# Gate and up projections by one-level Strassen block products, FFN tiles in three parts

**Profile.** One profiled execution on the slowest core, in us unless ns is written; L12 is line 12 of the kernel. 1 busy time (PEld: TensorE's weight loads), 2 busy tenths in 40 slices (PEclk: granted clock), 3 DMA queues, 4 the chain that ended last, 5 costly groups with the idle time before them and its releaser, 6 DMA issues. The chain is left out here.

```text
span 2285.3 us, 43475 instructions
## 1 busy us (share of the span) xinstructions
PE 2200.2 (96%) x17965; PEld 2103.6 (92%) x17965; DVE 1096.7 (48%) x1281; ACT 752.6 (33%) x1012; POOL 171.3 (7%) x169
## 2 busy tenths in 40 slices
PE   7999999979998999999999999999999899999998
PEld 7999999967776999999999999999875899999998
DVE  4444433368885444443345444433535644443344
ACT  4222222446663422222234222222212532222223
POOL 2000001010000100000102010001123100000100
PEclk9999999989998999999999999999999999999999
DMA  3333333435663333333223333332654223333322
GB/s 116 90 89 89 101 92 91 148 102 185 222 222 116 98 92 92 92 102 89 86 78 98 108 116 108 103 91 81 169 162 129 68 86 90 91 92 107 88 71 84
DMA packets 378699, 247.65 MB, mean 108 GB/s; under 512 B 8250, under 2 KB 362202, under 8 KB 378616
## 3 DMA queue, kind: packets, MB, share of 16 engines
q1 hardware_dynamic: 365944, 227.44, 33.0%
q0 software_dynamic: 3968, 14.79, 2.6%
q10 hardware_dynamic: 8704, 4.26, 0.7%
HBM read 232.92 MB, written 13.53 MB: 108 GB/s over the span
## 5 line engine op out<-in xcount | busy, mean ns | idle before, releaser
L255 PE MATMUL ps<-h_hi,w_hi 128*128 128x260 f32 x3712 | 757.6, 285 | 13.8 <-DVE w_lo L244 9.3
L255 PE MATMUL ps<-h_hi,w_lo 128*128 128x260 f32 x3712 | 750.3, 284 | 0.0
L255 PE MATMUL ps<-h_lo,w_hi 128*128 128x260 f32 x3712 | 748.8, 283 | 0.0
L240 ACT ACTIVATE w_hi<-w_raw 128x1024 fp32r<-128x1024 f32 (+1 forms) x314 | 353.8, 1127 | 1104.3 <-PE ps L255 1076.5
L255 PEld LDWEIGHTS ps<-h_hi,w_hi 128*128 128x128 f32 x3712 | 575.7, 189 | 26.5 <-issue 11.1
L255 PEld LDWEIGHTS ps<-h_hi,w_lo 128*128 128x128 f32 x3712 | 574.6, 189 | 0.0
L255 PEld LDWEIGHTS ps<-h_lo,w_hi 128*128 128x128 f32 x3712 | 573.5, 189 | 0.0
L244 DVE TENSOR_TENSOR w_lo<-w_raw,w_hi 128x1024 fp32r<-128x1024 f32 (+1 forms) x316 | 418.9, 1326 | 270.8 <-ACT w_hi L240 270.4
L255 PE MATMUL ps<-a_hi,w_hi 128*128 128x260 f32 x1408 | 283.7, 283 | 0.0
L255 PE MATMUL ps<-a_hi,w_lo 128*128 128x260 f32 x1408 | 283.1, 282 | 0.0
L255 PE MATMUL ps<-a_lo,w_hi 128*128 128x260 f32 x1408 | 282.5, 282 | 0.0
(11 more groups left out here) (235 smaller groups left out, 1593.7 us busy)
## 6 DMA issues: line engine op xcount, KB each, us to landing
w_raw<-in_ffn_wg SPq DMA_DIRECT2D x88, 512.0 KB, 3.8
w_raw<-in_ffn_wu SPq DMA_DIRECT2D x88, 512.0 KB, 3.8
w_raw<-in_ffn_wd SPq DMA_DIRECT2D x64, 704.0 KB, 4.4
kc<-in_cache_k SPq DMA_DIRECT2D x32, 512.0 KB, 5.7
vc<-in_cache_v SPq DMA_DIRECT2D x28, 512.0 KB, 6.1
w_raw<-in_attn_w_qkv SPq DMA_DIRECT2D x24, 512.0 KB, 4.7
g<-g_rows POOLq DMA_DIRECT2D x32, 268.0 KB, 5.2
w_raw<-in_ple_w_gate SPq DMA_DIRECT2D x16, 512.0 KB, 3.8
```

Source lines behind the costliest of these rows:

```text
L240: act.activation(w_hi[:, j, 0:cols], w_raw[:, j, 0:cols], ACT.Copy).then_inc(slab_hi, 1)
L255: ins = pe.matmul(out[:, b_, :], a[:, j, w], b[:, k0 + k, b_ * HALF:(b_ + 1) * HALF], start=(first and k == kts[0] and n == 0), stop=(last ...
```

**Starting point.**

- measured, median of 3: 2283.02 us (2282.66 to 2284.05)
- the profiled execution, its span: 2285.3 us
- TensorE matmul busy: 2200.2 us (96%), 17965 matmuls
- VectorE busy: 1096.7 us (48%)
- ScalarE busy: 752.6 us (33%)
- GpSimd busy: 171.3 us (7%)
- DMA: 247.65 MB, 108 GB/s on average
- mean granted TensorE clock: 0.988

**Task.**

```python
def swiglu(h, wg, wu, wd):
    return (jax.nn.silu(h @ wg) * (h @ wu)) @ wd
...
    x = x + 0.5 * swiglu(rmsnorm(x, norm_ffn1[i]), ffn1_wg[i], ffn1_wu[i], ffn1_wd[i])
    x = x + mixer_i(rmsnorm(x, norm_mix[i]))
    x = x + 0.5 * swiglu(rmsnorm(x, norm_ffn2[i]), ffn2_wg[i], ffn2_wu[i], ffn2_wd[i])
    x = x + sigmoid(rmsnorm(x, norm_ple[i]) @ ple_w_gate[i]) * (p[i] @ ple_w_proj[i])
```

**Patch.** The 1024 rows of a gate or up weight are taken as even and odd k-tiles, two 128-column tiles are taken together, and the tokens as two halves: a 2 x 2 by 2 x 2 block product. It is done with seven block products on four sums of weight blocks (GpSimd, `sums_pool`) and four sums of activation blocks (VectorE, `mixed_dve`), in Winograd's form. Each of the 88 pairs (11 gate and 11 up pairs in each of four FFNs) then has 7 x 4 k-tiles x 3 products = 84 matmuls; two separate tiles had 96. The weight is split in six pieces: one of 1024 columns (two blocks) and five of 512. ScalarE takes three of the seven results from PSUM (`kept`), VectorE adds the others to them, then multiplies by the RMS scale.

The FFN's tiles are done in parts of 8, 8 and 6. After each part a down projection over these tiles adds into `x`: four steps of two output tiles, 96 matmuls a step (72 in the last part). The number of down matmuls stays. The loops over tiles are written out. The activation blocks are made while the stage before the FFN runs, in place of `h_hi` and `h_lo`; buffers that no longer fit side by side share memory.

```diff
+PARTS = (4, 4, 3)
...
+        PLAN = []
+        for part, pairs in enumerate(PARTS):
+            first = sum(PARTS[:part])
+            for ql in range(pairs):
+                for kind in ("gate", "up"):
+                    PLAN.append(Step(kind, first + ql, ql, part, 0, 0, KD))
+            for i in range(KD // 2):
+                PLAN.append(Step("down", first + pairs - 1, pairs - 1, part, i, 2 * first, 2 * pairs))
...
+        BANK = (0, 1, 2, 3, 0, 1, 2)
+        ROW = (0, 1, 3, 5, 4, 6, 2)
+        READY = (1, 1, 2, 3, 4, 5, 6)
...
+            a11, a12, a21, a22 = (quarter(s % 2, b, o) for b in range(2) for o in range(2))
+            s1, s3, s2, s4 = (s_sum[:, b, :].rearrange("p (k c) -> p k c", c=P) for b in range(4))
...
+            free(2)
+            pool.tensor_tensor(s1, a21, a22, ALU.add).then_inc(s_sum_ok, 1)
+            free(3)
+            pool.tensor_tensor(s3, a11, a21, ALU.subtract).then_inc(s_sum_ok, 1)
+            free(4)
+            pool.wait_ge(s_sum_ok, n + 1)
+            pool.tensor_tensor(s2, s1, a11, ALU.subtract).then_inc(s_sum_ok, 1)
+            free(6)
+            pool.wait_ge(s_sum_ok, n + 3)
+            pool.tensor_tensor(s4, a12, s2, ALU.subtract).then_inc(s_sum_ok, 1)
...
+        def mixed_dve(dve, fi, m):
+            st = h_sum[fi]
+            i, n = divmod(m, 2)
+
+            def lo(r, a, b):
+                dve.wait_ge(h7_hi_ok, 12 * fi + 3 * i + r)
+                dve.tensor_tensor(h7_lo[:, i, a:b, :], st[:, a + (a > 0):b + (a > 0), :], h7_hi[:, i, a:b, :].bitcast(F32),
+                                  ALU.subtract).then_inc(h7_lo_ok, 1)
+
+            dve.wait_ge(h_in_ok, KD * fi + m + 1)
+            if n == 0:
+                dve.tensor_tensor(st[:, 4, :], st[:, 1, :], st[:, 0, :], ALU.subtract).then_inc(h_sum_ok, 1)
+                lo(1, 0, 1)
+            else:
+                dve.wait_ge(h_sum_ok, 16 * fi + 4 * i + 1)
+                dve.tensor_tensor(st[:, 5, :], st[:, 3, :], st[:, 4, :], ALU.subtract).then_inc(h_sum_ok, 1)
+                dve.tensor_tensor(st[:, 6, :], st[:, 3, :], st[:, 1, :], ALU.subtract).then_inc(h_sum_ok, 1)
+                dve.wait_ge(h_sum_ok, 16 * fi + 4 * i + 2)
+                dve.tensor_tensor(st[:, 7, :], st[:, 2, :], st[:, 5, :], ALU.subtract).then_inc(h_sum_ok, 1)
+                lo(2, 1, 3)
+                lo(3, 3, 7)
...
+        def part_lo_dve(dve, fi, s, r):
+            dve.wait_ge(part_hi, split_at(fi, s) + r + 1)
+            dve.tensor_tensor(split_target(w_lo, wx_lo, s, r), split_source(s, r), split_target(w_hi, wx_hi, s, r).bitcast(F32),
+                              ALU.subtract).then_inc(part_lo, 1)
...
+            def block(s, p, n, bank, other):
+                dve.wait_ge(part_mm, part_at(fi, s) + p)
+                dve.tensor_tensor(block_of(PLAN[s], n), bank_of(s, bank), block_of(PLAN[s], other), ALU.add).then_inc(block_ok, 1)
+
+            def whole_block(s):
+                st = PLAN[s]
+                c = s_gate2 if st.kind == "gate" else s_up2
+                if s == 0:
+                    dve.wait_ge(rms_ok, up["norm"] + 1)
+                dve.wait_ge(block_ok, block_at(fi, s) + 5)
+                dve.tensor_tensor(c, c, rms[:, :].unsqueeze(1).broadcast_to([P, 2, T]), ALU.mult).then_inc(scaled_ok, 1)
+                if st.kind == "up":
+                    dve.wait_ge(scaled_ok, scale_at(fi, s) + 1)
+                    dve.wait_ge(act_fn, up["fn"] + st.q + 1)
+                    dve.tensor_tensor(s_up2, s_act2[:, :, :], s_up2, ALU.mult).then_inc(prod_ok, 1)
+
+            def hidden_lo(st):
+                dve.wait_ge(a_hi_ok, up["hid"] + st.q + 1)
+                dve.tensor_tensor(a_lo[:, 2 * st.ql:2 * st.ql + 2, :], s_up2,
+                                  a_hi[:, 2 * st.ql:2 * st.ql + 2, :].bitcast(F32), ALU.subtract).then_inc(a_lo_ok, 1)
...
+            for s, st in enumerate(PLAN):
+                down_next = s + 1 < STEPS and PLAN[s + 1].kind == "down"
+                if st.kind != "down":
+                    dve.wait_ge(kept_ok, kept_at(fi, s) + 1)
+                    block(s, 2, 0, 1, 0)
+                    ahead(s + 1, 0)
+                    if st.kind == "gate" and st.ql:
+                        hidden_lo(PLAN[s - 1])
+                    if not down_next:
+                        ahead(s + 1, 1, 2)
+                    dve.wait_ge(kept_ok, kept_at(fi, s) + 3)
+                    block(s, 5, 2, 3, 1)
+                    dve.wait_ge(block_ok, block_at(fi, s) + 2)
+                    dve.tensor_tensor(block_of(st, 3), block_of(st, 2), block_of(st, 3), ALU.add).then_inc(block_ok, 1)
+                    if not down_next:
+                        ahead(s + 1, 3)
+                    block(s, 6, 2, 1, 2)
+                    if not down_next:
+                        ahead(s + 1, 4)
+                    block(s, 7, 1, 2, 1)
+                    whole_block(s)
+                    ahead(s + 1, *((1,) if down_next else (5,)))
+                else:
+                    if st.i == 0:
+                        hidden_lo(PLAN[s - 1])
+                    if st.part == LAST and st.i:
+                        x_post_dve(dve, down, layer, 2 * second + 1, 2 * st.i - 1)
+                    ffn_add(dve, fi, s, 0)
+                    ahead(s + 1, 0)
+                    if not down_next:
+                        ahead(s + 1, 1, 2, 3)
+                    if st.part == LAST and st.i < 3:
+                        x_post_dve(dve, down, layer, 2 * second + 1, 2 * st.i)
+                    if st.part < LAST or st.i < 3:
+                        ffn_add(dve, fi, s, 1)
+                    ahead(s + 1, *((1,) if down_next else (4, 5)))
...
+            def product(s, p, ks, start=True, stop=True):
+                out = bank_of(s, BANK[p])
+                r = (0, 0, 1, 2, 3, 4, 5)[p]
+                w = [slot_of(hi, wx, r) for hi, wx in ((w_hi, wx_hi), (w_lo, wx_lo))]
+                at_k = [(2 * k + p if p < 2 else k) * P for k in range(KD // 2)]
+                for k in ks:
+                    if s == 0:
+                        pe.wait_ge(h7_lo_ok, 12 * fi + 3 * k + (1, 2, 2, 3, 3, 3, 3)[ROW[p]])
+                    for n, (a, h) in enumerate(((w[0], h7_hi), (w[0], h7_lo), (w[1], h7_hi))):
+                        ins = pe.matmul(out, a[:, at_k[k]:at_k[k] + P], h[:, k, ROW[p], :],
+                                        start=start and p < 4 and k == 0 and n == 0 or start and p == 5 and k == 0 and n == 0,
+                                        stop=k == KD // 2 - 1 and n == 2 and p not in (0, 2), skip_group_check=p in (0, 2, 4, 6))
+                return ins
...
+            for s, st in enumerate(PLAN):
+                if st.kind == "down":
+                    prev = PLAN[s - 2]
+                    if prev.kind != "down":
+                        pe.wait_ge(block_ok, block_at(fi, s - 2) + 5)
+                    elif st.part < LAST:
+                        pe.wait_ge(x_part, x_part_at(fi, s - 2) + 2)
+                    else:
+                        pe.wait_ge(evac, down["tile"] + 2 * st.i - 2)
+                    if st.i == 0:
+                        pe.wait_ge(a_lo_ok, up["hid"] + st.q)
+                        for n in range(2):
+                            down_part(s, n, range(st.kt - 2))
+                        pe.wait_ge(a_lo_ok, up["hid"] + st.q + 1)
+                        for n in range(2):
+                            down_part(s, n, range(st.kt - 2, st.kt)).then_inc(part_mm, 1)
+                    else:
+                        for n in range(2):
+                            down_part(s, n, range(st.kt)).then_inc(part_mm, 1)
+                    continue
+                banks_free(s)
+                if s == 0:
+                    for p in range(4):
+                        weights_ready(s, p)
+                        product(s, p, range(KD // 2 - 1))
+                    for p in range(4):
+                        product(s, p, range(KD // 2 - 1, KD // 2)).then_inc(part_mm, 1)
+                for p in range(4 if s == 0 else 0, 7):
+                    weights_ready(s, p)
+                    if s == 1 and p == 2:
+                        pe.wait_ge(rms_ok, up["norm"] + 1)
+                    if p == 4:
+                        pe.wait_ge(kept_ok, kept_at(fi, s) + 1)
+                    if p == 5:
+                        pe.wait_ge(block_ok, block_at(fi, s) + 1)
+                    if p == 6:
+                        pe.wait_ge(kept_ok, kept_at(fi, s) + 2)
+                    product(s, p, range(KD // 2)).then_inc(part_mm, 1)
+                    if s == 0 and p == 5:
+                        pe.wait_ge(evac, up["tile"])
+                        stat_pe(pe, up, 1)
...
```

More of the change, by code:

```diff
@@ L1 @@
+from collections import namedtuple
 from contextlib import ExitStack
@@ L43 @@
 SLAB = KH * P
+BLK = KD // 2 * P
+PARTS = (4, 4, 3)
+PAIRS = sum(PARTS)
+FP = 2 * max(PARTS)
+R1, RA = 0, 2 * KD * T * 4
+RH = RA + 2 * FP * T * 4
+RW = RH + 2 * 4 * 7 * HALF * 4
```

(219 more changed lines are left out.)

516 lines of the change are left out of this document (241 added, 275 removed).

**Outcome.** The edit cost 2.2% of the run time.

The kernel after takes 2333.84 us (median of 4 runs, 2330.27 to 2335.15) against 2282.84 us before. The ratio is 1.0222, with a 95% interval of 1.0208 to 1.0237: 51 us slower. The profiled execution spans 2333.3 us.

The account below looks back on a forecast made before the run. The prediction took TensorE as the bound before and VectorE after in gate and up pairs. From 2283 us, minus 127 (matmuls), plus 80 (parts) and 15 (heads), came 2251 us; it predicted 2250 us, 2185 to 2325 in 8 cases of 10.

Parts of the forecast that it names:

- 1056 matmuls at 120 ns, 127 us saved: Gate and up stage: a pair falls from 96 to 84 matmuls, 11.5 to 10.1 us; over 88 pairs worth 127 us.
- VectorE and GpSimd take turns: Gate and up pairs: the engines alternate when both read two SBUF operands; four sums hold about 4.7 us of each pair.
- A pair at 11.8 us, of it 8.4 us VectorE's own and 3.4 us of blocking: Gate and up pairs: VectorE-bound at 11.8 us, 8.4 own work plus 3.4 blocking, 1.7 us over TensorE.
- Every part begins with TensorE some 6 us ahead, so that VectorE's slower pace is felt late: FFN parts: down steps restore TensorE's lead, so parts lose about 8, 8 and 4 us, 80 us over four FFNs.
- Heads at 15 us: Heads of the four FFNs: sums of activations and weights before the first pair add an estimated 15 us.
- down groups at nothing: Down projections behind the parts: down keeps its matmul count, and the forecast's sum has no added time for it.
- The sum: Whole kernel: 2283 - 127 + 80 + 15 = 2251 us.
- The other side: Gate and up pairs: sums never overlap VectorE's work; 13.1 us a pair, 2355 us; slower by over 0.2% had chance 0.30.

**Why the prediction was right in its mechanism and wrong in its size.**

The forecast was 2250 us, faster; the kernel took 2333.84 us, 2.2% slower than the 2282.84 us before. The main cause is that GpSimd's four sums of weight blocks hold VectorE up, and VectorE, not TensorE, then sets the pace of the gate and up pairs. In one pair of 12.09 us, in which VectorE had no gap, 3.69 us of its time was waiting while a sum ran; TensorE needs 10.1 us for a pair. With these sums left out the kernel took 2196.26 us: they cost 138 us, more than the 127 us that 1056 matmuls fewer give. The frame of the change (parts, activation blocks, and the heads, by which the start of each FFN up to the end of its first pair is meant) costs 35 us more: with plain products in that frame, and no weight sums, it took 2319.01 us against 2284.21. 2284 + 35 - 127 = 2192 us is close to the run without sums; 138 us on top is the change.

- **1056 matmuls at 120 ns, 127 us saved: right.** Without the sums the second part ran 672 matmuls in 80.86 us, with TensorE busy throughout.
- **VectorE and GpSimd take turns: right.** A low part of 1024 columns took 2.21 us beside a sum and 1.22 us without one; an addition of 260 columns with one operand in PSUM took 419 ns with the sums on GpSimd and 421 ns without. The Trainium skill (SBUF — State Buffer, SBUF: two separate sides) says that a VectorE instruction with two SBUF inputs contends with a GpSimd instruction that reads SBUF, and that the one that comes second is blocked fully. The traces agree, with these numbers: each VectorE operation held up in that pair was longer by what was left of the sum, 0.77 to 1.23 us, less 0.13 to 0.14 us.
- **A pair at 11.8 us, of it 8.4 us VectorE's own and 3.4 us of blocking: nearly right.** The trace of one gate pair shows 12.09 us, 8.40 and 3.69. (The terms given for the 8.4 us add up to 8.1, which is what VectorE was busy a pair without the sums.) In the second and third parts of the first FFN this cost 9.3 and 4.7 us; 8 and 4 were forecast.
- **Every part begins with TensorE some 6 us ahead, so that VectorE's slower pace is felt late: wrong for the first part.** This is the step that failed first, and the largest miss, 27 us over four FFNs. Behind a down group two to three pairs ran at 10.1 us before the pace fell to VectorE's. The first part follows no down group, but the making of the activation blocks, which loads the same VectorE: it was busy 26.99 of the 28.17 us up to the end of the first pair, and 22.05 of 47.07 us in a down group. Its seven further pairs lost 14.2 us in three FFNs and 16.6 us in the third, where GpSimd also makes the convolution's diagonals; 8 us had been counted for the whole part. The lower level of TensorE's clock makes about 1.6 of the 14.2 us; VectorE's pace makes the rest. Over four FFNs the pairs behind the first lost 59, 40 and 20.5 us (first, second, third parts), 120 us and not 80.
- **Heads at 15 us: too small, and down groups at nothing: wrong.** The first pairs took 17.4 to 19.0 us instead of 10.1, 34 us over four FFNs; 21 of these go when the sums are left out, so the turns were taken there too. The kernel before lost time at its FFN heads as well, 12 us: from the first gate matmul to the first down matmul its four FFNs took 257.3, 254.6, 259.3 and 254.6 us, and 2112 matmuls at 120 ns are 253.4. The stages ahead of the FFNs take longer: the first FFN starts at 33.9 us and not 24.7, the embedding gates take 54.6 us and not 48.8, the convolution's output projection 52.2 and not 48.6, 18.6 us together. The three down groups of an FFN take 130.6 us against 126.7 at 120 ns, 16 us over four FFNs.
- **The sum.** 40 us in the pairs (120 against 80), 25 us at the heads and ahead of them (34 - 12 + 19, some 40 us, against 15) and 16 us in the down groups are missing from the forecast of 2251 us: 2332 us, 2 us short of the measured time.
- **The other side.** The forecast named the way it could end slower: sums that never overlap with VectorE's work, 13.1 us a pair, 2355 us. The pair was 12.1 us, between that and the forecast; what took the time over the line was the first part and the frame.

Other explanations fell. That VectorE's own operations set the 12 us fell with the run without sums (the same 98 VectorE operations in the second part, 64.80 us busy against 86.40) and with the run that gave VectorE the four sums as well (2238.07 us). That TensorE's clock is the loss fell as well: in the second and third parts of the first FFN the granted clock was 1.00 throughout, and 9.3 and 4.7 us were lost there all the same. The clock, 0.972 on average in the change, was 0.985 without the sums and with them on VectorE; how much of the loss at the heads went by way of it is open. Nor did VectorE wait for the sums to be made: its idle time before the low parts of summed blocks (352 operations) is 5.5 us in all. With two sums on each engine the time was 2283.99 us, about half way.

The lowest time had the sums on VectorE, the convolution's diagonals made during a down group and two smaller edits at the heads that gained next to nothing: 2232.74 us, 0.9777 of the time before (0.9757 to 0.9797). With the sums on VectorE alone it was 2238.07 us, and the intervals overlap. What holds the remaining heads is open.

**What to carry to other kernels.**

An idle GpSimd was not free help for a busy VectorE here: where both read two SBUF operands, price a GpSimd operation as time taken from VectorE, and compare it with VectorE doing it itself (here some 0.9 us a sum against 0.6). When work moves from TensorE to the engines around it, compare their time per unit with TensorE's new, shorter time, and ask of every stretch whether it begins with a lead; here a part behind a down group, which left VectorE idle half of the time, had one, and a part behind other VectorE work had none. Price the frame of a change on its own, heads and group ends included.

**What the runs showed that was not expected.**

Some of this the forecast had not considered. The same sum of 512 columns takes 1.29 us on GpSimd and about 0.60 us in VectorE's sequence (two in 1.20 us, 89.36 to 90.56), so that giving VectorE four operations more shortened its pair from 12.09 to 10.79 us. The time went up by about as much for the first two sums on GpSimd as for the other two: 2238.07, 2283.99 and 2333.84 us with none, two and four of them there and the rest on VectorE. And VectorE's busy time was in part waiting: the same 2073 operations took 1750.0 us beside the sums and 1476.2 us without them.
